# Rows of the last 20 expert transfers by quarters of the second tokens, and a last gate on 32 tokens in four pieces of 256 columns

### What is the reference?

```python
def peer_ffn(h, wq, sub_keys, u, v):
    B, T, D = h.shape
    f32 = jnp.float32
    tokens = h.reshape(-1, PEER_TOKEN_BLOCK, D)

    def token_block(xt):
        q = (xt @ wq).astype(f32).reshape(PEER_TOKEN_BLOCK, PEER_HEADS, 2, PEER_DKEY // 2)
        s = jnp.einsum('thcd,hckd->thck', q, sub_keys.astype(f32))
        top_s, top_i = lax.top_k(s, PEER_TOPK)
        cand = top_s[:, :, 0, :, None] + top_s[:, :, 1, None, :]
        best_s, best_c = lax.top_k(cand.reshape(PEER_TOKEN_BLOCK, PEER_HEADS, PEER_TOPK * PEER_TOPK), PEER_TOPK)
        i1 = jnp.take_along_axis(top_i[:, :, 0], best_c // PEER_TOPK, axis=-1)
        i2 = jnp.take_along_axis(top_i[:, :, 1], best_c % PEER_TOPK, axis=-1)
        expert = i1 * PEER_NKEYS + i2
        w = jax.nn.softmax(best_s, axis=-1)
        act = jax.nn.gelu(jnp.einsum('thkd,td->thk', u[expert].astype(f32), xt.astype(f32)))
        return jnp.einsum('thk,thkd->td', w * act, v[expert].astype(f32))

    return lax.map(token_block, tokens).reshape(B, T, D).astype(h.dtype)

def second_inputs(seed: int = 0) -> dict:
    key = jax.random.key(seed)

# at the end of second_block
        h = h + peer_ffn(rmsnorm_2(h, ffn_norm[i]), peer_wq[i], peer_keys[i], peer_u[i], peer_v[i])
        gate = jax.nn.sigmoid(rmsnorm_2(h, ple_gate_norm[i]) @ ple_gate_w[i])
        h = h + (p[i] @ ple_proj[i]) * gate
```

### Which lines change?

The last 20 transfers are no longer 20 of two slots each for 64 tokens. They are 10 that bring four slots' rows for tokens 64 to 95 of the tile and then 10 for tokens 96 to 127; the diagonal is a 128 x 32 matrix that adds four quarters. Tokens 64 to 95 are therefore summed 10 transfers early, and their gate's products are made behind the sums of four later slots. The last gate has 32 tokens, and each gate of 32 tokens is laid out as four groups of 256 columns of the result on the four quarters of the partitions, so that its sigmoid, product and sum work on 128 x 256. The low tokens' sigmoid is made as a hyperbolic tangent and finished while slots still run. Each gate of 32 tokens is stored by four DMAs of 32 rows x 1 KB where before the 64 tokens were stored by four DMAs of 64 rows.

```diff
@@ -148,12 +148,17 @@
 PAIR_FROM = SLOTS - 2 * PAIRS
 LOW, HIGH = slice(0, SIDE), slice(SIDE, P)
 SIDES = (LOW, HIGH)
-WIDE = 3 * P
-
-
-def side_of(g):
-
-    return (g - PAIR_FROM) // PAIRS
+BACK = P // 4
+FOURS = PAIRS // 2
+FOUR_FROM = PAIR_FROM + PAIRS
+GROUPS = tuple(slice(n * BACK, (n + 1) * BACK) for n in range(4))
+BACKS = GROUPS[2:]
+PARTS = (LOW,) + BACKS
+
+
+def part_of(g):
+
+    return 0 if g < FOUR_FROM else 1 + (g - FOUR_FROM) // FOURS
 
 
 def page_of(g):
...
@@ -382,14 +388,15 @@
 
 
         acc = sum_banks = (pp[:, 1], pp[:, 0])
-        last_gates = (pa[:, HALF:HALF + WIDE], pa[:, 0:HALF - WIDE])
-        LAST_PARTS = ((0, WIDE), (WIDE, HALF))
-        last_ple, last_y, last_gate = (nq[:, n * HALF:(n + 1) * HALF] for n in range(3))
+        back_gates = (pa[:, 0:SEQ], pa[:, HALF:HALF + SEQ])
+        back_turned = (pa[:, D + HALF:D + HALF + SEQ], pa[:, D:D + SEQ])
+        back_ple, back_y, back_gate = ([nq[:, (n * 3 + i) * SEQ:(n * 3 + i + 1) * SEQ] for n in range(2)] for i in range(3))
+        back_scale = (stat[:, 59:60], stat[:, 58:59])
         pp_flat = pp[:, :, :, :].rearrange("p a b n -> p (a b n)")
         acc_row = (pp_flat[:, D:2 * D], pp_flat[:, 0:D])
         rstd = stat[:, 56:58]
         xn = [xc[:, t * D:(t + 1) * D] for t in range(NT)]
-        side_xn = (xn[0], early[:, :])
+        part_xn = (xn[0], early[:, :], xn[0])
         pscores = (spare[:, 0:2 * D], vv[:, :])
 
         kept = h3[:, :, 0:P]
@@ -529,10 +536,12 @@
             sp.dma_start(out[0:P, :], x3[:, 0, :]).then_inc(s["stored"], 16)
             sp.wait_ge(s["y_made"], 3)
             sp.dma_start(out[P:P + SIDE, :], x3[LOW, 1, :]).then_inc(s["stored"], 16)
-            for n, (a, b) in enumerate(LAST_PARTS):
+            for n in range(2):
                 sp.wait_ge(s["y_made"], 4 + n)
-                sp.dma_start(out[P + SIDE:2 * P, a:b], last_y[LOW, a:b]).then_inc(s["stored"], 16)
-            sp.wait_ge(s["stored"], 16 * (2 + 2 * len(LAST_PARTS)))
+                for j in range(4) if n == 0 else (0, 1):
+                    sp.dma_start(out[P + SIDE + n * BACK:P + SIDE + (n + 1) * BACK, j * SEQ:(j + 1) * SEQ],
+                                 back_y[n][GROUPS[j], :]).then_inc(s["stored"], 16)
+            sp.wait_ge(s["stored"], 16 * (2 + 8))
 
 
         @block.gpsimd
@@ -1232,7 +1241,8 @@
             def expert_half(g, c):
                 t, n = g // TILE_SLOTS, g % DIAGS
                 if g >= PAIR_FROM:
-                    return nc.tensor.matmul(acc[t][SIDES[side_of(g)], c, :], diag[:, n * P:n * P + SIDE],
+                    return nc.tensor.matmul(acc[t][PARTS[part_of(g)], c, :],
+                                            diag[:, n * P:n * P + (SIDE if g < FOUR_FROM else BACK)],
                                             rows_uv[page_of(g)][:, D + c * HALF:D + (c + 1) * HALF],
                                             start=False, stop=True, skip_group_check=True)
                 return nc.tensor.matmul(acc[t][:, c, :], diag[:, n * P:(n + 1) * P],
@@ -1253,14 +1263,21 @@
                     ins.then_inc(s["half_summed" if c == 0 else "row_used"], 1)
 
             def turn_half(c):
-                pe.wait_ge(s["h2_made"], 3 + c)
-                turn_side(1, range(4 * c, 4 * c + 4)).then_inc(s["turned"], 1)
-
-            def turn_side(side, ks):
+                pe.wait_ge(s["h2_made"], 4 + c)
+                turn_back(1, range(4 * c, 4 * c + 4)).then_inc(s["turned"], 1)
+
+            def turn_low():
+
+                for k in range(KC):
+                    ins = nc.tensor.transpose(pa[:, D + k * SIDE:D + (k + 1) * SIDE], x3[LOW, 1, k * P:(k + 1) * P],
+                                              ident[LOW, LOW])
+                return ins
+
+            def turn_back(n, ks):
 
                 for k in ks:
-                    ins = nc.tensor.transpose(pa[:, D + side * HALF + k * SIDE:D + side * HALF + (k + 1) * SIDE],
-                                              x3[SIDES[side], 1, k * P:(k + 1) * P], ident[SIDES[side], SIDES[side]])
+                    ins = nc.tensor.transpose(back_turned[n][:, k * BACK:(k + 1) * BACK],
+                                              x3[BACKS[n], 1, k * P:(k + 1) * P], ident[BACKS[n], BACKS[n]])
                 return ins
 
             def low_gate(c, k):
@@ -1268,13 +1285,14 @@
                 return nc.tensor.matmul(acc[0][LOW, c, :], h3[:, k, P:P + SIDE], chunk(f"gw{c}", k),
                                         start=(k == 0), stop=(k == KC - 1))
 
-            def high_gate(n, ks):
-
-                a, b = LAST_PARTS[n]
+            def back_gate_of(n, ks):
+
                 for k in ks:
-                    for c in range(2):
-                        ins = nc.tensor.matmul(last_gates[n][SIDES[c], :], h3[:, k, P + SIDE:2 * P],
-                                               chunk(f"gw{c}", k)[:, a:b], start=(k == 0), stop=(k == KC - 1))
+                    for j in range(4):
+                        ins = nc.tensor.matmul(back_gates[n][GROUPS[j], :],
+                                               h3[:, k, P + SIDE + n * BACK:P + SIDE + (n + 1) * BACK],
+                                               chunk(f"gw{j // 2}", k)[:, j % 2 * SEQ:(j % 2 + 1) * SEQ],
+                                               start=(k == 0), stop=(k == KC - 1))
                 return ins
 
             def second_tokens(g):
@@ -1395,7 +1413,7 @@
                 second_tokens(g)
             between = first_gate()
             for g in range(TILE_SLOTS, SLOTS - LAST):
-                k = g - (PAIR_FROM + PAIRS + 6)
+                k = g - (FOUR_FROM + 3)
                 if k == 0:
                     pe.wait_ge(s["normed"], 3 * NT)
                 if k in range(KC):
@@ -1411,19 +1429,28 @@
                 expert_sum(g)
                 second_tokens(g)
                 next(between, None)
-                if g == PAIR_FROM + PAIRS + 3:
+                if g == FOUR_FROM + 1:
                     pe.wait_ge(s["h2_made"], 2)
-                    turn_side(0, range(KC)).then_inc(s["turned"], 1)
+                    turn_low().then_inc(s["turned"], 1)
+                if g == FOUR_FROM + FOURS + 1:
+                    pe.wait_ge(s["h2_made"], 3)
+                    turn_back(0, range(KC)).then_inc(s["turned"], 1)
+                k = 2 * (g - (FOUR_FROM + FOURS + 3))
+                if k in range(KC):
+                    if k == 0:
+                        pe.wait_ge(s["normed"], 3 * NT + 1)
+                    ins = back_gate_of(0, (k, k + 1))
+                    if k == KC - 2:
+                        ins.then_inc(s["gate_full"], 1)
             last_sums()
 
 
-            pe.wait_ge(s["normed"], 3 * NT + 1)
-            high_gate(0, range(2))
+            pe.wait_ge(s["normed"], 3 * NT + 2)
+            back_gate_of(1, range(2))
             turn_half(1)
-            high_gate(0, range(2, 4))
-            pe.wait_ge(s["normed"], 3 * NT + 2)
-            high_gate(0, range(4, KC)).then_inc(s["gate_full"], 1)
-            high_gate(1, range(KC)).then_inc(s["gate_full"], 1)
+            back_gate_of(1, range(2, 4))
+            pe.wait_ge(s["normed"], 3 * NT + 3)
+            back_gate_of(1, range(4, KC)).then_inc(s["gate_full"], 1)
 
 
         @block.scalar
@@ -1760,9 +1787,9 @@
                     if g >= DIAGS:
                         act.wait_ge(s["row_used"], g - DIAGS + 1)
                     n = g % DIAGS
-                    words = P if g < PAIR_FROM else SIDE
-                    nc.scalar.activation(diag[:, n * P:n * P + words], ident[:, :] if g < PAIR_FROM else two_idents,
-                                         ACT.Copy, scale=wk[:, g % LAG:g % LAG + 1]).then_inc(s["diag_made"], 1)
+                    ones_at = ident[:, :] if g < PAIR_FROM else two_idents if g < FOUR_FROM else four_idents
+                    words = P if g < PAIR_FROM else SIDE if g < FOUR_FROM else BACK
+                    nc.scalar.activation(diag[:, n * P:n * P + words], ones_at, ACT.Copy, scale=wk[:, g % LAG:g % LAG + 1]).then_inc(s["diag_made"], 1)
 
             def tile_sums(t):
 
@@ -1788,22 +1815,29 @@
                                      pa[:, c * D:(c + 1) * D].rearrange("p (t n) -> p t n", t=NT), ACT.Copy)\
                     .then_inc(s["ple_moved"], 1)
 
-            def copy_half(side, half):
-
-                nc.scalar.activation(side_xn[side][SIDES[half], :], xn[1][SIDES[side], :], ACT.Copy)\
+            def copy_part(part, n):
+
+                to = SIDES if part == 0 else GROUPS
+                nc.scalar.activation(part_xn[part][to[n], :], xn[1][PARTS[part], :], ACT.Copy)\
                     .then_inc(s["halves_copied"], 1)
 
-            def side_std(side):
-
-                rows = SIDES[side]
-                act.wait_ge(s["squares_summed"], 2 * NT + 1 + side)
+            def part_summed(part):
+
+                act.wait_ge(s["row_used"], FOUR_FROM + part * FOURS)
```

(207 more changed lines are left out.)

### What did one profiled run look like?

The page is one execution under the profiler, slowest core; times in us unless marked ns, Lnnn a source line. Parts: engine busy times, 40 slices in busy tenths (PEclk is TensorE's granted clock), DMA queues, the critical chain, the costliest instruction groups (busy, mean ns, idle before and its releaser), DMA issues.

```text
span 1074.1 us, 11376 instructions
## 1 busy us (share of the span) xinstructions
PE 982.7 (91%) x3829; PEld 554.2 (52%) x3829; DVE 694.3 (65%) x1576; ACT 468.1 (44%) x1212; POOL 306.1 (28%) x307
## 2 busy tenths in 40 slices
PE   8999999999999998999899798998898997877777
PEld 7999668444795565644454353555333433221122
DVE  5869756123553489787686676767667778755455
ACT  1254346111363147554644544355434455633344
POOL 4000000010000043554444343454334345443340
PEclk9999999999999999999999899999899999999999
DMA  8435342334627279999999999999999999999994
GB/s 331 166 134 230 150 157 89 131 109 161 245 92 310 103 291 422 419 407 422 422 421 420 422 420 422 419 422 421 421 421 421 422 421 414 419 423 421 421 422 150
DMA packets 46650, 347.31 MB, mean 323 GB/s; under 512 B 5088, under 2 KB 6496, under 8 KB 9088
## 3 DMA queue, kind: packets, MB, share of 16 engines
q0 software_dynamic: 37584, 269.89, 60.7%
q1 hardware_dynamic: 8848, 76.56, 18.9%
q10 hardware_dynamic: 160, 0.13, 0.0%
HBM read 345.25 MB, written 1.05 MB: 322 GB/s over the span
## 4 chain that ended last, share of the span: by engine, by line
PE 55%; DMA 28%; DVE 8%; ACT 6%; issue 2%; POOL 0%; SPq 0%; DVEq 0%; ACTq 0%
PE pp L1238 15%; DMA xc_rg<-in_peer_uv,small 12%; DMA gl<-in_peer_uv,lamt 7%; PE pp L780 5%; PE pp L738 5%; PE pp L776 4%; DMA spare<-in_peer_uv,small 4%; PE pp L697 3%; PE pp L907 3%; DMA ig<-in_peer_uv,small 3%; PE pp L885 3%; PE pp L927 3%; PE pp L734 2%; PE pp L1124 2%; DMA ga<-in_peer_uv,small 1%
## 5 line engine op out<-in xcount | busy, mean ns | idle before, releaser
L1746 ACT ACTIVATE small<-small 128x1 f32<-128x1 f32 x256 | 51.6, 201 | 310.7 <-DVE small L2560 309.9
L1764 ACT ACTIVATE diag<-ident,small 128x128 f32<-128x128 f32 x216 | 86.7, 402 | 7.1
L1238 PE MATMUL pp<-sm,diag 128*128 128x512 f32 x108 | 55.4, 637 | 13.1 <-ACT diag L1764 13.1
L1754 ACT ACTIVATE small<-small 128x1 f32<-128x1 f32 x216 | 63.6, 294 | 7.8
L1238 PE MATMUL pp<-gl,diag 128*128 128x512 f32 x108 | 52.6, 610 | 11.1 <-ACT diag L1764 11.1
L1238 PE MATMUL pp<-kT,diag 128*128 128x512 f32 x108 | 54.1, 625 | 8.0 <-ACT diag L1764 7.6
L591 POOL IOTA tail<- 128x256 int32 x1 | 0.3, 342 | 211.7 <-DVE xs L2163 211.7
L1238 PE MATMUL pp<-ig,diag 128*128 128x512 f32 x108 | 54.6, 630 | 6.4 <-ACT diag L1764 6.4
L649 POOL DMA_INDIRECT ig<-in_peer_uv,small x27 | 32.7, 1209 | 96.4 <-PE pa L1189 53.6
L1238 PE MATMUL pp<-xc_rg,diag 128*128 128x512 f32 x108 | 51.6, 600 | 8.2 <-ACT diag L1764 8.2
L780 PE MATMUL pp<-hT,ring 128*128 128x256 f32 x256 | 58.1, 381 | 0.0
(11 more groups left out here) (608 smaller groups left out, 2154.5 us busy)
## 6 DMA issues: line engine op xcount, KB each, us to landing
ring<-in_wall SPq DMA_DIRECT2D x31, 2048.0 KB, 7.8
ring<-in_wall SPq DMA_DIRECT2D x3, 512.0 KB, 8.4
ring<-in_wall SPq DMA_DIRECT2D x1, 1280.0 KB, 10.0
xs<-in_x SPq DMA_DIRECT2D x2, 512.0 KB, 3.7
post_g<-in_rows POOLq DMA_DIRECT2D x2, 512.0 KB, 8.6
tail<-in_wall SPq DMA_DIRECT2D x1, 1024.0 KB, 10.7
kT<-in_wall SPq DMA_DIRECT2D x1, 1024.0 KB, 12.7
lt<-in_sub_keys SPq DMA_DIRECT2D x1, 1024.0 KB, 8.1
```

The source lines that it names most:

```text
L1238: return nc.tensor.matmul(acc[t][:, c, :], diag[:, n * P:(n + 1) * P], rows_uv[page_of(g)][:, D + c * HALF:D + (c + 1) * HALF], start=Fals ...
L1746: nc.scalar.activation(acts[:, at:at + BATCH], dots[:, at:at + BATCH], ACT.Gelu_apprx_tanh)\
L1754: ins = nc.scalar.activation(wk[:, g % LAG:g % LAG + 1], acts[:, g % LAG:g % LAG + 1], ACT.Copy, scale=probs[:, g:g + 1] if g < PAIR_FROM else
L1764: nc.scalar.activation(diag[:, n * P:n * P + words], ident[:, :] if g < PAIR_FROM else two_idents, ACT.Copy, scale=wk[:, g % LAG:g % LAG + ...
```

### How fast was the old version?

| | before |
|---|---|
| median of three runs | 1074.98 us |
| the profiled execution's own time | 1076.01 us |
| its span in the trace | 1074.1 us |
| mean granted clock of TensorE | 0.987 |
| PE / DVE / ACT / POOL busy | 91% / 65% / 44% / 28% |
| DMA queues, share of the 16 engines over the span, q0 and q1 | 60.7% and 18.9% |

### What did the forecast say?

Row transfers, one slot every 2.49 us, were taken as the bound until the last rows land. The last y_made 2.4 us earlier, less what late sums and store issues give back, left 1.4 us: 1073.6 us, within 1072.2 to 1075.4.

### What happened to the run time?

Run time went up by 1.2%.

| | before | after |
|---|---|---|
| median | 1074.99 us (5 runs, 1074.9 to 1076.3) | 1088.21 us (5 runs, 1086.67 to 1090.47) |
| ratio, 95% interval | | 1.0122 (1.0111 to 1.0133) |
| span of the profiled execution | 1074.1 us | 1085.7 us |

The change costs 13.2 us. The tail behind the last sums did become shorter. The loss lies ahead of it, in eight slots in which the rows are no longer what PE waits for.

A forecast was written before the change was run, and what follows sets the result against it.

The forecast's parts named there:

- The step that failed: Up to the last rows: the change moves the same bytes, so the last row should land as before.
- The last gate in half the time, since four groups run side by side: Behind the last row: 32 tokens in four groups of 256 columns take 3.3 us instead of about 6.6.
- Gate products of the third quarter behind four sums, 2.55 us a slot: On PE: eight gate matmuls per k pair behind four slots' sums, 1.7 + 0.85 = 2.55 us against 2.49.
- What is given back at the last sums and in the stores: PE and VectorE 0.2 to 0.3 us late at the last slot; SyncE's last store issue at 71.1, not 71.6.
- The strongest way to the other side: Four column groups not side by side: sums slip 3 us, last gate keeps 6.6; about 1077.5 us; slower had 0.10.
- The sum for the tail: Behind the last row, less what is given back: between 0.5 and 2.1 us gained, 1.4 taken.

### Why was the prediction wrong?

The forecast was 1073.6 us, 1.4 less than before; measured were 1088.21 us, 13.2 more.

- **The main cause.** The change made the sums 32 columns wide while the gate products of the low 64 tokens, which stand between them, stayed 64 wide. TensorE ran the two side by side while both were 64 wide (starts 0.01 us apart) and runs them one after another when the widths differ. Each of eight slots takes 3.96 us instead of 2.49, 11.8 us in all, and a delay of some 1.4 us ahead of them (a table load on ScalarE), which PE made up within these slots before, stays: 31.7 us instead of 18.4. With those gate products also made 32 wide and nothing else altered, the kernel took 1075.36 us (the kernel before, run beside it, took 1076.25; ratio 0.999, interval 0.9981 to 0.9999); with the sums of seven of the eight slots padded to 64 columns and the gate untouched it took 1075.88 us (ratio 1.0); with the 32-wide gate put into the kernel before, beside its 64-wide sums, that kernel took 1086.28 us (1.0098). The page "TensorEngine Tiling (Array Packing)" of the Trainium skill says under Key Properties that changing the tiling mode, not just the tile, drains TensorE; the traces agree in that the two widths take turns, with 0.11 to 0.14 us for a change beside the overlap that is lost.
- **The step that failed** was the first: the same bytes move, so the last row lands as before, and only what stands behind it can move. Bytes were the bound only while PE's work in a slot stayed under 2.49 us. The prediction priced the new gate products behind four sums but not the old ones between eight others; it took silently that they would stay hidden. With 3.96 us a slot PE became the bound, the pages came free late and the DMA moved 347 GB/s instead of 409 from 1020 to 1055 us.
- **The last gate in half the time, since four groups run side by side:** right. 48 of its 64 matmuls take 2.81 us, so all would take 3.7 us; 3.3 was forecast, against 6.6 before. It isn't on the path any more: that goes by the square root, the table load and the sigmoid, as forecast. From the last sum to the last y_made it is 6.3 us instead of 8.6; 2.4 us less was forecast, 2.2 came.
- **Gate products of the third quarter behind four sums, 2.55 us a slot:** right in size, 2.58 us (the sum of one slot starts at 1062.47 us, that of the next at 1065.05), though not as the forecast had it. Of the 16 gate matmuls in the trace 12 start beside the sum's; only four, whose columns of the array are the sum's own, run behind it, one after another, in 0.86 us. That four groups abreast behind the sum would also take 0.85 us is luck.
- **What is given back at the last sums and in the stores:** near in size, as the kernel with the low gate made 32 wide shows. Its last sums end at 1063.48 us instead of 1063.02 (0.46 late, 0.2 to 0.3 forecast). But they wait there for the last row's transfer, which lands at 1060.12 us, and not for the work of PE or VectorE that the forecast named; why it lands later than before stays open. SyncE issues six stores, 0.42 us each, and the last issue starts at 1071.2 us instead of 1071.6; 1071.1 was forecast. So of 1.8 us gained up to the last y_made, 1.0 is left in the span.
- **The strongest way to the other side** was named as four 32-wide groups that would not run side by side. They do. It was the neighbour of the right question: which widths run side by side, not how many groups.

The sum for the tail was about right (1.4 us less forecast, 0.9 less in medians once the widths agreed). What was missing was one term of 13.3 us.

### What carries over to other kernels?

When a change alters the shape of one matmul, look for the matmuls that stand between its instances on TensorE, and not only at the new ones: if two kinds overlap today (starts 0.01 us apart in the timeline), write down the shapes of both and keep their widths equal. Here it was worth 1.3% to split a 64-wide product into two 32-wide ones, or to pad a 32-wide one with zeros. And "the DMA bounds this stretch" holds only until another engine's work per slot passes the slot's length, so that length is a price to check every addition against.

### What did the runs show of the hardware?

- Matmuls on column groups of equal width run side by side: two of 64 (starts 0.01 us apart), three of 32 (with the low gate made 32 wide, two of its matmuls beside one of the sum), four of 32 (48 matmuls of 256 columns in the last gate take 2.81 us, and four in a row 0.86). Of unequal width (64 and 32) they run one after another, whether the 32-wide one is the sum or the gate. No run tried other widths.
- A matmul doesn't wait for an earlier one of the same width on other columns. In the slots with the third quarter's gate (L1292), which the program issues behind all of the sum's matmuls (L1244), 12 of its 16 matmuls start while the sum's still run, and the four that share the sum's columns come last. The timeline of the kernel after:

```profile
1059.87 0.62 PE L1244 MATMUL pp<-kT,diag 128*32 128x512 f32 x1 [0.87 <-ACT diag L1792]
1059.88 0.64 PE L1292 MATMUL pa<-ring,hT 128*32 128x256 f32 x6
...
1060.75 0.63 PE L1292 MATMUL pa<-ring,hT 128*32 128x256 f32 x6
1061.18 0.59 PE L1244 MATMUL pp<-kT,diag 128*32 128x512 f32 x1
...
1061.61 1.03 PE L1292 MATMUL pa<-ring,hT 128*32 128x256 f32 x4
```

- Each change of width costs 0.11 to 0.14 us beside the lost overlap, and the weights of the matmul after it are not loaded earlier: PEld sat idle 0.81 to 0.84 us before each such load, where between matmuls of equal width it was 0.28 to 0.32.
